# Pooling mixer reordered to bands on x first and projection after, by channel groups, with the first expert's tokens picked on TensorE

**Profile.** How to read it: one execution, slowest core, us unless ns; L and a number is a source line. 1 busy time by engine, 2 the same in 40 slices (tenths; PEclk the granted TensorE clock), 3 DMA queues, 4 the chain that set the end, 5 groups by cost and what they waited for, 6 DMA issues and landing times.

```text
span 343.2 us, 9551 instructions
## 1 busy us (share of the span) xinstructions
PE 302.2 (88%) x4283; PEld 246.4 (72%) x4283; DVE 88.5 (26%) x242; ACT 68.9 (20%) x153; POOL 43.9 (13%) x61
## 2 busy tenths in 40 slices
PE   0499995299999999999999999999999999998480
PEld 0288995179999999999999999999864454443120
DVE  0231456870020202020202020202021011102795
ACT  1253541101121212121212121211111111101241
POOL 4000011221020202020202020202021021101043
PEclk9999995569999999999999999999999999999787
DMA  7999999898999999999999999999999999994905
GB/s 245 402 418 424 419 423 419 347 329 312 346 388 347 419 369 417 376 422 363 419 368 419 371 421 364 414 363 420 369 417 372 371 404 389 422 388 170 407 14 238
DMA packets 21709, 126.16 MB, mean 368 GB/s; under 512 B 3099, under 2 KB 4139, under 8 KB 8864
## 3 DMA queue, kind: packets, MB, share of 16 engines
q1 hardware_dynamic: 17040, 111.94, 82.6%
q0 software_dynamic: 3904, 10.94, 9.1%
q10 hardware_dynamic: 720, 2.62, 2.2%
HBM read 118.42 MB, written 9.70 MB: 373 GB/s over the span
## 4 chain that ended last, share of the span: by engine, by line
PE 82%; DMA 8%; DVE 7%; issue 1%; ACT 1%; SPq 0%; POOL 0%; POOLq 0%; DVEq 0%; ACTq 0%
PE bank L1060 29%; PE bank L1057 18%; PE bank L1051 17%; DMA ring<-in_pool_w 4%; PE bank L951 4%; PE bank L1037 4%; PE bank L984 3%; DMA ring<-expert_parts 2%; PE bank L1045 2%; PE bank L966 2%; PE bank L967 2%; DVE h L909 1%; DVE h L917 1%; DVE h L922 1%; PE bank L976 1%; PE bank L1022 1%
## 5 line engine op out<-in xcount | busy, mean ns | idle before, releaser
L1060 PE MATMUL bank<-ring,x_in 128*32 128x128 f32 x960 | 110.0, 275 | 0.0
L1057 PE MATMUL bank<-ring,x_in 128*32 128x384 f32 x960 | 108.8, 492 | 0.0
L1060 PEld LDWEIGHTS bank<-ring,x_in 128*32 128x32 f32 x960 | 104.0, 111 | 0.3
L822 DVE COPY yrow<-bank 32x128 f32<-32x128 f32 (+2 forms) x46 | 18.5, 402 | 141.9 <-PE bank L1060 103.0
L1060 PE MATMUL bank<-ring,act_in 128*32 128x128 f32 x480 | 54.0, 273 | 0.0
L1057 PE MATMUL bank<-ring,act_in 128*32 128x384 f32 x480 | 53.4, 486 | 0.0
L1060 PEld LDWEIGHTS bank<-ring,act_in 128*32 128x32 f32 x480 | 52.4, 110 | 0.0
L1051 PE MATMUL bank<-ring,x_in 128*32 128x256 f32 x768 | 44.2, 380 | 0.0
L1057 PEld LDWEIGHTS bank<-ring,x_in 128*32 128x32 f32 x960 | 37.7, 111 | 3.1 <-issue 1.7
L1051 PEld LDWEIGHTS bank<-ring,x_in 128*32 128x32 f32 x768 | 24.4, 110 | 15.7 <-issue 1.6
L569 ACT ACTIVATE yrow<-bank 32x128 f32<-32x128 f32 (+2 forms) x46 | 16.6, 360 | 66.7 <-PE bank L1060 47.3
(11 more groups left out here) (132 smaller groups left out, 219.7 us busy)
## 6 DMA issues: line engine op xcount, KB each, us to landing
ring<-in_w_gate SPq DMA_DIRECT2D x32, 1024.0 KB, 10.0
ring<-in_w_up SPq DMA_DIRECT2D x32, 1024.0 KB, 11.2
ring<-in_w_down SPq DMA_DIRECT2D x32, 1024.0 KB, 11.6
ring<-expert_parts SPq DMA_DIRECT2D x4, 1024.0 KB, 9.4
h<-in_x ACTq DMA_DIRECT2D x4, 512.0 KB, 11.9
ring<-in_x_t SPq DMA_DIRECT2D x4, 512.0 KB, 15.8
normed_rows<-ring POOLq DMA_DIRECT2D x4, 512.0 KB, 10.0
out<-h SPq DMA_DIRECT2D x4, 512.0 KB, 2.6
```

Source lines behind the costliest of these rows:

```text
L822: ins = v.tensor_copy(yrow[rows_, e % 2, cols], src)
L1057: pe.matmul(dst[j * TILE:(j + 1) * TILE, 0:THREE], of_tile(j), w[:, 0:THREE], start=start, stop=stop)
L1060: last = pe.matmul(dst[CAP:P, j * QUARTER:(j + 1) * QUARTER], of_tile(j), w[:, THREE:HALF], start=start and j == 0, stop=stop, skip_group_ ...
```

**Starting point.**

| | before |
|---|---|
| time, median of 3 | 344.85 us |
| profiled execution, its time | 345.0 us |
| profiled execution, span | 343.2 us |
| TensorE (PE) busy | 302.2 us, 88% |
| VectorE (DVE) busy | 88.5 us, 26% |
| ScalarE (ACT) busy | 68.9 us, 20% |
| GpSimd (POOL) busy | 43.9 us, 13% |
| HBM read / written | 118.42 MB / 9.70 MB, 373 GB/s over the span |
| DMA packets | 21709, 126.16 MB |

**Computes.**

```python
def pool_mixer(xn, w_pool, scale):           # xn = rmsnorm(x, mix_norm), (1, 512, 1024)
    cs = jnp.pad(jnp.cumsum(xf, axis=1), ((0, 0), (1, 0), (0, 0)))
    for g, w in enumerate(POOL_WINDOWS):     # (2, 4, 8, 16)
        c = cs[..., sl]                      # sl: 256 channels of group g
        lower = jnp.pad(c[:, :S + 1 - w], ((0, 0), (w - 1, 0), (0, 0)))
        outs.append((c[:, 1:] - lower) / count[None, :, None] - xf[..., sl])
    y = jnp.einsum('bsgc,gcd->bsgd', pooled, w_pool).reshape(B, S, D)
    return y * scale

h = x + pool_mixer(rmsnorm(x, mix_norm), pool_w, pool_scale)
hn = rmsnorm(h, ffn_norm)
# hier_moe(hn): group = argmax(hn @ w_gr + b_gr), top 2 of its 4 experts by hn @ w_er + b_er,
# y = sum over both of weight * (silu(hn @ w_gate[e]) * (hn @ w_up[e])) @ w_down[e]
# w_gate, w_up: (16, 1024, 512); w_down: (16, 512, 1024)
out = rmsnorm(h + hier_moe(hn), final_norm)
```

**Modification.** The four 128x144 bands of a token tile (128 outputs and 16 that reach into the next tile) are scaled by the tile's RMSNorm factors, and x itself is the stationary side, so that one product per tile and 128 channels gives the pooled values already transposed. The projection follows, by groups of 256 channels, and the addition, the squares and the transposes go by groups too. The router's product has the router's weights stationary, four blocks of 32 columns side by side, and a second small product adds the four and turns them back. The transposed x and the broadcast of `ffn_norm` are no longer loaded; `ffn_norm` is applied where the rows are copied into `x_in`. Visit 0 no longer gathers: `pick_rows` multiplies the normed rows in SBUF by one-hots of the expert's slots. The mixer's tensors stand in the ring in the order in which they come free. Some removed blocks, the host's layout and the overflow path are left out here.

```diff
-BAND_NOW, BAND_PREV, BAND_FIRST, BANDS = 0, 4, 8, 12
+REACH = 16
+BAND_FIRST, BAND_NOW = 0, 1
+BAND_WIDTH = len(WINDOWS) * (P + REACH)
...
+    c[:, STACK:STACK + ROUTER] = np.arange(P)[:, None] % ROUTER == np.arange(ROUTER)
...
+        first_onehot = act[:, 0:NT * CAP].rearrange("p (i s) -> p i s", i=NT)
...
-        WP, PSCALE, BAND, Z, XT, ROWS = 9, 10, 11, 12, 14, 16
+        ovalue_now = mask[:, 0:NT, 0:2]
+        SCALED, PSCALE, WP, XT, ROUTE, ROWS = 9, 11, 12, 13, 15, 16
+        both = ring[:, SCALED:SCALED + 2, :].rearrange("p u w -> p (u w)")
+        scaled = both[:, 0:NT * BAND_WIDTH].rearrange("p (i g t) -> p i g t", i=NT, g=len(WINDOWS))
+        band = both[:, NT * BAND_WIDTH:(NT + 2) * BAND_WIDTH].rearrange("p (n w) -> p n w", n=2)
+        pscale = ring[:, PSCALE, 0:D]
         wp = ring[:, WP, :].rearrange("p (j d) -> p j d", j=ND)
...
+        pooled = ring[:, XT:XT + 2, :].rearrange("p u w -> p (u w)").rearrange("p (j t) -> p j t", j=ND)
+        hT = pooled
+        wr = ring[:, ROUTE, 0:ND * ROUTER].rearrange("p (j n) -> p j n", j=ND)
+        logits_T = ring[:, ROUTE, ND * ROUTER:ND * ROUTER + T]
         rows = ring[:, ROWS:ROWS + 2, :].rearrange("p u w -> p (u w)").rearrange("p (i d) -> p i d", i=NT)
-        ffnb = yrow[:, 0, :]
...
-            def load_pool_w(a):
+            sp.dma_start(h[:, 0, :], x[0:P, :]).then_inc(x_loaded[0], 16)
+            sp.dma_start(band, bands.rearrange("p (n w) -> p n w", n=2)).then_inc(bands_loaded, 16)
+            sp.dma_start(h[:, 2, :], x[2 * P:3 * P, :]).then_inc(x_loaded[2], 16)
+            for a in range(2):
                 half = slice(a * (ND // 2), (a + 1) * (ND // 2))
                 sp.dma_start(wp[:, half, :], pool_w[2 * a:2 * a + 2].rearrange("g (c p) d -> p (g c) d", p=P))\
                     .then_inc(pool_w_loaded[a], 16)
...
             expert = {}
             for u, (e, m, a) in enumerate(in_order):
                 s = u % UNITS
                 if u >= UNITS:
                     sp.wait_ge(used, u - UNITS + 1)
+                elif s == SCALED:
+                    sp.wait_ge(pooled_psum, ND)
+                elif s == PSCALE:
+                    sp.wait_ge(wp_ready, ND)
                 elif s == WP:
-                    sp.wait_ge(z_psum, NT)
-                elif s == BAND:
-                    sp.wait_ge(mix_done, NT)
+                    sp.wait_ge(mix_done, 2 * len(WINDOWS))
                 elif s == XT:
+                    sp.wait_ge(logits_T_psum, 1)
+                elif s == ROUTE:
                     sp.wait_ge(logits_done, 1)
                 elif s == ROWS:
                     sp.wait_ge(rows_stored, 16 * NT)
+                    sp.wait_ge(xT_psum, 2)
...
-            gather_rows(0)
...
+            def scale_bands(i):
+                actv.activation(scaled[:, i].rearrange("p g t -> p (g t)"), band[:, BAND_NOW, :], ACT.Copy,
+                                scale=rstd[:, 0, i:i + 1]).then_inc(scaled_ready[i], 1)
+            def copy_pooled(j):
+                actv.wait_ge(pooled_psum, j + 1)
+                actv.activation(pooled[:, j, :], bank[j][:, :], ACT.Copy).then_inc(pooled_ready[0], 1)
+            def copy_hT(j):
+                actv.wait_ge(hT_psum, j + 1)
+                actv.activation(hT[:, j, :], bank[j][:, :], ACT.Copy).then_inc(hT_ready[0], 1)
+            def square_h(part, first, end, b):
+                actv.wait_ge(h_ready, 2 * (end - 1) + b + 1)
+                for i in (2 * b, 2 * b + 1):
+                    square(h[:, i, first * GC:end * GC], ss_h[:, i, part:part + 1])
+            for i in range(2):
                 actv.wait_ge(x_loaded[i], 16)
-                square(0, i)
-            square_x(0)
-            square_x(1)
+                square(h[:, i, :], ss[:, 0, i:i + 1])
             square_root(1, 0, slice(0, 2))
...
+            for i in range(2, 4):
+                actv.wait_ge(x_loaded[i], 16)
+                square(h[:, i, :], ss[:, 0, i:i + 1])
             square_root(2, 0, slice(2, 4))
-            norm_z(1)
             actv.wait_ge(rstd_ready, 2)
-            norm_z(2)
-            norm_z(3)
+            actv.wait_ge(bands_loaded, 16)
+            scale_bands(2)
+            scale_bands(3)
             actv.wait_ge(consts_loaded, 16)
             actv.activation(count_by[:, :, :], cst[:, BEFORE * P:(ONES + 1) * P].rearrange("p (n t) -> p n t", n=2),
                             ACT.Copy).then_inc(count_by_ready, 1)
-            square_h(0)
+            for j in range(0, ND, CPG):
+                copy_pooled(j)
             copy_hT(0)
...
+            for b in range(2):
+                square_h(0, 0, 2, b)
             copy_hT(2)
-            square_h(3)
-            square_root(4, 1, slice(2, 4))
-            copy_hT(3)
+            for b in range(2):
+                square_h(1, 2, 3, b)
+            copy_hT(4)
+            square_h(2, 3, 4, 0)
+            copy_hT(6)
+            square_h(2, 3, 4, 1)
+            square_root(3, 1, slice(0, NT))
+            actv.wait_ge(logits_T_psum, 1)
+            actv.activation(logits_T[:, 0:T // 2], bank[0][:, 0:T // 2], ACT.Copy).then_inc(logits_T_ready[0], 1)
+            actv.wait_ge(rstd_ready, 3)
+            for i in range(NT):
+                actv.activation(rows[:, i, :], h[:, i, :], ACT.Copy, scale=rstd[:, 1, i:i + 1]).then_inc(r_ready, 1)
...
-                actv.activation(x_in[:, e % 2, 0:4, 0:places(e)], bank_of_rows(2, e), ACT.Copy).then_inc(x_in_ready[0], 1)
+                for j in range(4):
+                    ins = actv.activation(x_in[:, e % 2, j, 0:places(e)], bank_of_rows(2, e)[:, j, :], ACT.Copy,
+                                          scale=ffnn[:, j:j + 1])
+                ins.then_inc(x_in_ready[0], 1)
...
+            def scale_bands(i):
+                v.tensor_scalar(scaled[:, i].rearrange("p g t -> p (g t)"),
+                                band[:, BAND_NOW if i else BAND_FIRST, :], rstd[:, 0, i:i + 1], None, ALU.mult)\
+                    .then_inc(scaled_ready[i], 1)
+            def copy_pooled(j):
+                v.wait_ge(pooled_psum, j + 1)
+                v.tensor_copy(pooled[:, j, :], bank[j][:, :]).then_inc(pooled_ready[1], 1)
+            def copy_hT(j):
+                v.wait_ge(hT_psum, j + 1)
+                v.tensor_copy(hT[:, j, :], bank[j][:, :]).then_inc(hT_ready[1], 1)
+            def add_mixed(g):
+                for b in range(NT // 2):
+                    v.wait_ge(mix_done, 2 * g + b + 1)
+                    part_of_h = h[:, 2 * b:2 * b + 2, g * GC:(g + 1) * GC]
+                    v.tensor_tensor(part_of_h, bank[2 * g + b][:, :].rearrange("p (i d) -> p i d", i=2), part_of_h,
+                                    ALU.add).then_inc(h_ready, 1)
+            chain(rsqrt_mean(1, 0, slice(0, 2)))
+            v.sem_inc(rstd_ready, 1)
+            v.wait_ge(bands_loaded, 16)
+            scale_bands(0)
+            scale_bands(1)
+            rsqrt_mean(2, 0, slice(2, 4)).then_inc(rstd_ready, 1)
             v.wait_ge(small_loaded, 16)
             v.wait_ge(pscale_loaded, 16)
             for j in range(ND):
...
                 g = j // CPG
                 v.scalar_tensor_tensor(wp[:, j, :], wp[:, j, :], mixn[:, j:j + 1], pscale[:, g * GC:(g + 1) * GC],
                                        ALU.mult, ALU.mult).then_inc(wp_ready, 1)
...
+            for j in range(1, ND, CPG):
+                copy_pooled(j)
+            v.wait_ge(wr_loaded, 16)
+            v.tensor_tensor(wr, wr, ffnn.unsqueeze(2).to_broadcast([P, ND, ROUTER]), ALU.mult).then_inc(wr_ready, 1)
             v.memset(mask[:, NT, :], 0.0)
             add_mixed(0)
             add_mixed(1)
-            v.wait_ge(ffnb_loaded, 16)
-            chain(rsqrt_mean(3, 1, slice(0, 2)))
+            copy_hT(1)
             add_mixed(2)
-            norm_rows(0)
-            norm_rows(1)
+            copy_hT(3)
             add_mixed(3)
-            chain(rsqrt_mean(4, 1, slice(2, 4)))
-            norm_rows(2)
-            norm_rows(3)
+            copy_hT(5)
+            copy_hT(7)
+            chain(rsqrt_mean(3, 1, slice(0, NT)))
+            v.sem_inc(rstd_ready, 1)
+            v.wait_ge(logits_T_psum, 1)
+            v.tensor_copy(logits_T[:, T // 2:T], bank[1][:, 0:T // 2]).then_inc(logits_T_ready[1], 1)
             v.wait_ge(logits_done, 1)
             chain(v.tensor_tensor(L[:, :, :], bank[6][:, 0:NT * NR].rearrange("p (i n) -> p i n", i=NT),
             chain(v.scalar_tensor_tensor(pos[:, 0], bank[1][:, 0:NT * E].rearrange("p (i e) -> p i e", i=NT), 1.0,
                                          mask[:, 0:NT, :], ALU.add, ALU.mult))
             chain(v.tensor_scalar(pos[:, 1], pos[:, 0], -1.0, None, ALU.add))
+            for i in range(NT):
+                v.tensor_scalar(first_onehot[:, i, :], cst[:, SLOT * P:SLOT * P + CAP], pos[:, 1, i, 0:1], None,
...
-                v.tensor_copy(x_in[:, e % 2, 4:8, 0:places(e)], bank_of_rows(3, e)).then_inc(x_in_ready[1], 1)
```

(175 more changed lines are left out.)

113 lines of the change are left out of this document (28 added, 85 removed).

**Estimate beforehand.** The prediction took TensorE to bound the kernel from visit 0 up to the tail. From 344.85 us it took 9 for the mixer and added 1 for the picks, giving about 336.5 us, range 332 to 341.

**After the run.** New time over old: 0.9707, so faster.

The kernel after takes 335.1 us (median of 4 runs, 334.86 to 335.29) where the kernel before took 344.96 beside it (344.4 to 346.45): a ratio of 0.9707, with a 95% interval of 0.9676 to 0.9738. That is 9.9 us less.

The account below looks back on a forecast made before the run.

Parts of the forecast that it names:

- Where the chain ends: Visits: TensorE is busy up to the tail and the weight queue waits for it, so an earlier visit 0 moves the end equally.
- The mixer's term: Mixer up to the logits: earlier start, cheaper band products and router, less one more tail; logits 8 to 10 us earlier.
- the 2 for a tail: End of the mixer: one more tail of addition, transpose and copy costs about 2 us.
- 1.2 to 4.2 us for the start: Mixer's start on TensorE: at 13 to 16 us instead of 17.22, as less stands ahead of x and the bands.
- 4 for pooling: Mixer's band products: 28 of 256 columns become 32 of 144 or fewer, 12 us become about 8.
- 5 to 6 for the router: Logits at the mixer's end: 9 us in all become 3 to 4 with 16 products four abreast, copies and small products.
- The picks' term: Slots to visit 0: gather replaced by 32 products, 6.8 to 11 us, plus 0.9 of one-hots; costs 0 to 2 us.
- The way it could have been slower: Weight stream: units 16 and 17 wait for the picks; start only 2 us earlier and a 4 us stall give 347 us.

**Why the prediction was right.**

**The main cause, shown.** The time falls by 9.9 us because visit 0 starts 8.5 us earlier (64.16 instead of 72.62 us), and at full clock, worth 1.3 us more; the visits and the tail behind it are as long as before. With the weight loads let go as in the change, that start needs both halves of it. The new mixer with the gather kept took 346.63 us, and the picks in the old mixer 346.95, each a little slower than the kernel before (345.2 beside them). The mixer brings the logits 12.0 us earlier, the picks take the stored rows out of the chain in front of visit 0. The picks aren't the only way to that: with the gather kept and the weight loads held back until the rows were stored, the kernel took 337.88 us, a ratio of 0.9792, which is some 7 of the 9.9 us.

**Where the chain ends: right.** The prediction said that TensorE bounds the visits, so that an earlier visit 0 moves the end by as much. Its lead of 9.8 us after half a gate product is the 9.9 us of the span. The same holds in an added delay: with 2 MB of copies ahead of x the picks start 7.7 us later and the time grows by 7.3.

**The mixer's term: right in kind, too small.** I forecast the logits 8 to 10 us earlier and took 9; they came 12.0 earlier. Three sizes were off. TensorE starts at 10.2 us, not at 13 to 16: the first two tiles of x alone let it begin, and it pools them while the others land. The last tiles arrive at 12.7 and cost a pause of 1.3 us. The pooling products, for which I took 8 us, needed 10.6 (6.6 for the first half, 4.0 for the second), but the first half ends at 16.8, before the main run of the old mixer had begun (17.2). From the first router product to the read of the logits it takes 4.6 us, against my 3 to 4 plus part of the 2 for a tail, where the old way took 9. With that old router product in the new kernel the time was 341.9 us, 6.8 more, because 32 products with 20 moving columns took 9.7 us and the granted clock fell to 0.50 under them (64 records from 40.3 to 50.0 us; 11 records a microsecond until 44, 6 from 45 on). In that run the logits are read 6.0 us later, so the router's new form is about half of the mixer's gain, near the 5 to 6 us that I counted for it. The forecast's own terms add up to more than it took: 1.2 to 4.2 us for the start, 4 for pooling and 5 to 6 for the router, less 2 for the tail, are 8.2 to 12.2 us earlier, not 8 to 10.

The price of the old form is in the stationary side: at full clock its products cost 1.70 us for 16 records, 106 ns each, with only 20 columns moving, while pooling products with 144 moving cost hardly more, 124 ns (3.98 us for 32). The Trainium skill, in "TensorE: Matmul & The Clock Gate", section "LDWEIGHTS (loading the stationary operand)", puts a weight load at its columns divided by 1.2, in ns, whatever the rows: 107 ns for 128 columns, as an estimate by that page. The trace agrees for 128 columns; the 32-column loads of the visits, which run side by side, have records of 110 ns, where the same rule of that page gives 27, as an estimate.

**The picks' term: too small.** I forecast that this step would cost 0 to 2 us, partly paid back by the clock, and took 1; its terms (0.9 of one-hots, 6.8 to 11 of picks, less 7.5) give 0.2 to 4.4. From logits to visit 0 it was 3.5 us slower, with 1.3 paid back: 2.2. The parts were priced well: 0.8 us of one-hots, and picks of 10.1 us inside my 6.8 to 11. What I counted too low was that most of them run at half clock, and that the other slot sums still stand behind them (0.5 us). In the old kernel the picks alone cost 1.75 us, close to these 2.2.

**What the prediction didn't see.** It took the 7.5 us from slots to visit 0 as the gather's, and as the price that the picks replace. In the trace of the kernel before they aren't the gather's (start us, busy us, engine, line, operation, idle before and what ended it):

```profile
66.25 1.05 POOL L410 DMA_INDIRECT gx<-normed_rows,slots  x1 [11.96 <-DVE slots L732]
...
69.36 0.38 PE L1022 MATMUL bank<-value,onehot 128*128 128x14 f16 x8 [4.29 <-DVEq L765]
...
69.75 1.56 PE L1022 MATMUL bank<-value,half_onehot 128*128 128x12 f16 x8
...
71.16 1.52 PE L1037 MATMUL bank<-cst,gx 96*128 96x96 f32 x8
```

The gather landed 3.6 us after its issue, at 69.9, and was hidden: TensorE waited 4.3 us for VectorE to sort the visits, ran the other slot sums for 2.0 us and only then the transposes. The picks fill that wait. That the path in front of visit 0 was some 7.5 us long without the stored rows held only in the old mixer, whose last store, issued at 53.8, took 11.2 us and landed as the slots came, at 65. In the new mixer with the gather kept the slots come at 53, but the last store lands at 62.1 and the gather takes 9.0 us, 21 us from slots to visit 0. The store waits behind weights: with the weight loads held back until the rows were stored, it took 5.1 us instead of 14.9 and the kernel 337.88 instead of 346.63. That the gather's 9.0 us come from weight loads too is argued only, from its 3.6 us in the old kernel and 9.4 beside 4 MB of weights.

The earlier loads of the change are then double-edged: they fill the ring earlier, and they make the stored rows too late for visit 0. The sum came out near because the picks, whatever they cost, don't depend on any of it, and in part by luck: two errors of opposite sign, 3 us too little from the mixer and 1.2 us too little for the picks, left the sum 1.8 us too high (336.85 against 335.1; the forecast rounded it to 336.5).

The Trainium skill, in "DMA: Bandwidth & Descriptors", section "Queues, rings and completion order", says that each DMA engine takes turns between the queues that have work, a packet at a time. The stores are issued on GpSimd's queue and the weights on SyncE's; in the trace a queue of their own didn't make the stores quick (14.9 us for the last, with the engines full at 416 to 424 GB/s), which agrees with engines that are shared.

**The way it could have been slower.** I named the weight stream: units 16 and 17 wait for the picks, and visits might stall. They are issued at 64.87, but TensorE waits for no weight load in any visit. The slack is real but small: 3 MB of copies added in visits 2 to 5 made the kernel 4.6 us slower, by 1.6 us in the last visits and 3.1 in the tail. The 3 MB less that the change moves are not the gain by themselves: the new mixer with the gather kept moves 2.8 MB less than the kernel before and is no faster.

What stays open is how the mixer's 12.0 us split beyond the router's 6; the pooling ahead of the projection was not run by itself with the old order of loads.

**What to carry to other kernels.**

When two parts of a change feed one point, price each against the path that the other leaves behind, not against the one in the old profile: here each half alone made the kernel slower by 1.4 to 1.8 us, and both together made it 9.9 us faster. Loads that are let go early fill the queue in front of small transfers that the next step waits for; a store of 0.5 MB to DRAM that was hidden at one time took 15 us at another, on the path, and work on an idle engine, even at a poor price, can be the way around it. Small stationary sides are worth arranging for when few columns move, and starting on the first two tiles of an input buys time: with 2 MB ahead of x that start was lost and the kernel took 7.3 us more, for some 5 us of transfer.

**What was unexpected of the hardware.**

- The first 16 pooling products took 6.6 us and the next 16 of the same size 4.0, while the profile shows a granted clock of 1.00 for both; between 11 and 15 us the trace has 6 records a microsecond, from 15 us on 9. Six a microsecond is the pace of the picks too (6 to 7) where their granted clock reads 0.50. The runs don't say why.
- The granted clock fell to 0.50 under a TensorE that was busy all the time, when its products had 128 stationary and 20 moving columns (32 products in 9.7 us). It did so in the kernel before as well: 1.70 us for 16 records, then 5.59 for 32.
- An indirect gather of 96 rows took 9.0 and 9.4 us beside weight loads and 3.6 in the kernel before, and a 0.5 MB store 14.9 us behind weight loads and 5.1 without them.
